# Four conditioning tiles of the second norm loaded into spare parts of the arena, ahead of the FFN tiles

## The chip, the core and the metric

The kernel runs on one core of a Trainium2 chip. The metric is the device time of one execution in microseconds (us). Times of engines and transfers come from the hardware profiler's trace of one execution.

## What is computed

Two layers of a diffusion trunk run on 128 context tokens and 128 latent tokens (below: the two token groups, g = 0 and g = 1), with a model width of 1024. The change touches layer 0, between its mixer and its feed-forward network (FFN):

```
p_sh1, p_sc1, p_g1, p_sh2, p_sc2, p_g2 = adaln(c_ctx, w_ada[layer], b_ada[layer])
s_sh1, s_sc1, s_g1, s_sh2, s_sc2, s_g2 = adaln(c, w_ada[layer], b_ada[layer])
...
yp, Cp, n_p, m_p = even_mixer(hp, *ev, C0, n0, m0)
...
xp = xp + p_g1 * yp
hp = modulate(rmsnorm(xp, norm2_g[layer]), p_sh2, p_sc2)
...
fp = swiglu(hp, ff_w1[i], ff_w3[i], ff_w2[i])
xp = xp + p_g2 * fp
```

`adaln` multiplies the conditioning vector by `w_ada` (1024 x 6144 for each layer) and cuts the result in six: shifts, scales and gates. Layer 1 is windowed attention and a mixture of eight experts, each with three matrices of the FFN's size.

## The kernel before

All work is ordered by hand: each engine has one written program, and semaphores tie the programs together. ACT is ScalarE, DVE is VectorE, PE is TensorE, POOL is GpSimd; SP is SyncE, which only issues loads.

**The stream of tiles.** Every weight matrix is cut into tiles of 128 x 2048 floats (1 MiB, two loads of 512 KB). The list `stream` sets the order in which SP issues them. A tile goes to the next of `RAW` = 4 slots of `raw`, and SP first waits (`tile_free`) until the tile that held the slot before is used up. Four tiles, `APART`, don't take part in this ring: they go to parts of `arena`, a large buffer whose parts change their use from stage to stage. SP works through the list strictly in order.

There are two sorts of tiles. A *split* tile is copied by ACT into a high part (`high_of`, L564), DVE takes the rest as a low part (`low_of`, L571), and PE multiplies both with the split inputs. An *adaLN* tile (`ada_half(i)`) is multiplied raw by PE with the conditioning vectors: four narrow products, whose sums are needed much later, in layer 1. `put_ada(16)` and `put_ada(17)` are the four half tiles 32 to 35.

**From the mixer to the FFN.** PE runs the out projection (tiles OUT[0] to OUT[3], `out_proj`). In this time ACT writes the gate rows to memory (L991, `gate_rows`), POOL waits for that write and loads them back, spread over all partitions (L819, two loads of 512 KB into `Gb`), and DVE multiplies the projection by them and adds to the residual (L1464 and L1465, four pieces; between the second and the third it takes the low parts of FF[0] and FF[1]). Then come norm 2 (`norm_rows`, L1421), PE's transposes of the normed rows (`turn_rows(2)`, L2087, eight for each token group), the modulation by ACT (L974) and DVE (L1440), the split of the inputs (L1448), and the FFN's first product (`wide`). ACT and DVE need the transposes of both token groups for the first half of the inputs.

Between the out projection and the FFN, PE does half tiles 32 to 34, the transposes, half tile 35 and four products that nobody reads (`idle_products`). FFN tiles are numbered in the order A0, B0, A1, B1, W0, A2, ...: FF[0] and FF[1] are A0 and B0.

Of the kernel before, what the change touches and what calls it, by code (L numbers as in the profile page):

```python
# [124 lines left out]
def trunk(nc, a, o):  # L125

    with ExitStack() as ctx:
# [5 lines left out]
        def sem(name):  # L133
            return ctx.enter_context(nc.semaphore(name))
# [70 lines left out]
        def ar(at, n):  # L205
            return arena[:, at:at + n]
# [66 lines left out]
        apart_l = [sem(f"ld_apart{i}") for i in range(4)]  # L273
# [83 lines left out]
        iz_ok = sem("hyena_gated")  # L357
# [77 lines left out]
        stream, ada_half_of, IN, AD = [], [], [], {}  # L435

        def put_ada_half(i):

            m = i // 2
            AD[i] = len(stream)  # L440
            stream.append(halves(a["w_ada"][m // NB], 512 * (m % NB))[i % 2])
            ada_half_of.append(i)

        def put_ada(i):

            put_ada_half(2 * i)
            put_ada_half(2 * i + 1)

        def put(tiles, t):

            tiles.append(len(stream))
            stream.append(t)
            ada_half_of.append(None)
# [24 lines left out]
        for t in halves(a["ev_w_out"][0], 0) + halves(a["ev_w_out"][0], 512):  # L478
            put(OUT, t)

        def order(n_chunks):
            for c in range(n_chunks):
                yield "A", c
                yield "B", c
                if c:
                    yield "W", c - 1
            yield "W", n_chunks - 1

        APART_AT = {9: 39, 14: 40, 19: 42, 24: 45}
        for j, kind_chunk in enumerate(order(NCH)):  # L490
            if j == 2:
                put_ada(16)
                put_ada(17)
            if j in APART_AT:
                put_ada_half(APART_AT[j])
            put(FF, kind_chunk)
# [19 lines left out]
        def sp_of(n):  # L516

            return n_split_before[n] if n < MOE0 else n - n_ada_before[MOE0]

        APART = {AD[h]: c for h, c in zip(APART_AT.values(), (0, 2048, 5632, 14080))}  # L520
        ring = [n for n in range(MOE0) if n not in APART]

        def raw_turn(n):

            return n - sum(m < n for m in APART)

        def tile_free(eng, n):

            if n < MOE0 and ada_half_of[n] is not None:
                eng.wait_ge(ada_used, ada_half_of[n] + 1)  # L530
            else:
                eng.wait_ge(lo_ok, sp_of(n) + 1)
# [5 lines left out]
        def raw_slot(n):  # L538

            if n < MOE0:  # L540
                if n in APART:
                    return ar(APART[n], 2048), apart_l[list(APART).index(n)], 32
                s, fills = raw_turn(n) % RAW, raw_turn(n) // RAW + 1
            else:
                s = (n - MOE0) % RAWX
                fills = (n - MOE0) // RAWX + 1
                if s < RAW:
                    s = (len(ring) + s) % RAW
                    fills += len(range(s, len(ring), RAW))
            place = raw[:, s, :] if s < RAW else ar(2048 * (s - RAW), 2048)  # L550
            return place, slot[s], 32 * fills
# [135 lines left out]
        @block.sync  # L687
        def _(sp):
            def load_rows(n, src):

                k, w = src.shape[1] // 2, src.shape[2]
                place, filled, _ = raw_slot(n)
                for h in range(2):
                    sp.dma_start(place[:, k * w * h:k * w * (h + 1)].rearrange("p (k n) -> p k n", k=k),  # L694
                                 src[:, k * h:k * (h + 1), :]).then_inc(filled, 16)

            def load(n, kind, c, w1, w3, w2):

                place, filled, _ = raw_slot(n)
                cols_, rows_ = slice(TW * c, TW * c + TW), slice(HALFK * (kind == "B"), HALFK * (kind == "B") + HALFK)  # L700
                if kind == "W":
                    for i in range(2):
                        sp.dma_start(place[:, D * i:D * i + D], w2(2 * c + i)).then_inc(filled, 16)
                else:
                    t = place.rearrange("p (k n) -> p k n", k=HALFK)
                    sp.dma_start(t[:, :, 0:TW], w1(rows_, cols_)).then_inc(filled, 16)
                    sp.dma_start(t[:, :, TW:2 * TW], w3(rows_, cols_)).then_inc(filled, 16)

            w1 = a["ff_w1"][0].rearrange("(k p) n -> p k n", p=P)
            w3 = a["ff_w3"][0].rearrange("(k p) n -> p k n", p=P)  # L710
            w2 = a["ff_w2"][0].rearrange("(j p) n -> p j n", p=P)
            for n, src in enumerate(stream):
                if n in APART:
                    sp.wait_ge(used, sp_of(FF[0]) + 1)
                    sp.wait_ge(stored_st, STATE_STORES)
                elif raw_turn(n) >= RAW:
                    tile_free(sp, ring[raw_turn(n) - RAW])
                if n in FF:
                    load(n, *src, lambda r, n: w1[:, r, n], lambda r, n: w3[:, r, n], lambda i: w2[:, i, :])
                else:  # L720
                    load_rows(n, src)
            e1 = a["moe_w1"][0].rearrange("e (k p) n -> e p k n", p=P)
            e3 = a["moe_w3"][0].rearrange("e (k p) n -> e p k n", p=P)
            e2 = a["moe_w2"][0].rearrange("e (j p) n -> e p j n", p=P)

            def experts(r):
                f = experts_of(r)
                for n, (kind, t) in enumerate(order(f[3])):
                    e, c = t // NCH, t % NCH
                    if r == 0 and n < RAW:  # L730
                        tile_free(sp, ring[n - RAW])
                    elif r == 0 and n < RAWX:

                        sp.wait_ge(used, sp_of(AOUT[0]) + 1)
                        sp.wait_ge(stored_kv, 32)
                    else:
                        sp.wait_ge(lo_ok, n_split(f, n - RAWX))
                    load(f[2] + n, kind, c, lambda r, n: e1[e, :, r, n], lambda r, n: e3[e, :, r, n],
                         lambda i: e2[e, :, i, :])

            experts(0)
            sp.wait_ge(r_ok, 1)
            crowded = sp.value_load(flag[0:1, 0:1], min_val=0, max_val=1)
            with sp.If(crowded > 0):
                experts(1)
                sp.wait_ge(stored, 16 * 8)

            sp.wait_ge(stored_st, STATE_STORES)
            sp.wait_ge(stored_n, 16 * NDIR)
            sp.wait_ge(stored_kv, 32)  # L750
            sp.wait_ge(stored, 16 * 4)
# [1275 lines left out]
        def _(eng):  # L2027
# [16 lines left out]
            def ada_half(i):  # L2044

                n, m = AD[i], i // 2
                p = phase_of(m)
                first, last = (i == 2 * PHASES[p][0]), (i == 2 * PHASES[p][1] - 1)
                row = 2 * (m - PHASES[p][0])
                place, filled, count = raw_slot(n)  # L2050
                eng.wait_ge(filled, count)
                if first and p == 1:
                    eng.wait_ge(ada_stg, 1)
                if first and p == 2:
                    eng.wait_ge(gt_r, 1)
                w = place.rearrange("p (k n) -> p k n", k=HALFK)
                for kk in range(HALFK):
                    k = HALFK * (i % 2) + kk
                    ins = mm(bank[PHASE_BANKS[p]][32 * kk:32 * kk + 32, :], condz[:, k, 30 - row:62 - row], w[:, kk, :], first, last)
                ins.then_inc(ada_used, 1)  # L2060
# [20 lines left out]
            def turn_half(s, g):  # L2081

                eng.wait_ge(rows_ok, 2 * s + g + 1)
                for q in (2 * g, 2 * g + 1):
                    for j in range(4):
                        c = 512 * (q % 2) + P * j
                        ins = pe.transpose(bank[4 + q][:, P * j:P * j + P], xn[:, g, c:c + P], ident)  # L2087
                    ins.then_inc(turned, 1)

            def turn_rows(s):  # L2090

                for g in range(G):
                    turn_half(s, g)
# [103 lines left out]
            for f in range(2):  # L2197
                for g in range(G):
                    c = ROWS * (G * f + g)
# [223 lines left out]

            ada(16)
            ada_half(34)
            turn_rows(2)
            eng.wait_ge(ro_t, 4)
            ada_half(35)
            idle_products(0, 4)
            for c in range(NCH):  # L2430
                wide(FFN0, c, 0)
# [66 lines left out]
            for v in range(KV):  # L2498
# [7 lines left out]
                for q in range(3):  # L2506
                    n = 3 * v + q
# [4 lines left out]
                    for j in range(4):  # L2512
                        i = 4 * q + j
# [39 lines left out]
            for q in range(4):  # L2553
                h, g = q // 2, q % 2
# [129 lines left out]
```

## Time and profile before

| | |
|---|---|
| three runs | 1338.31, 1340.74, 1340.79 us; median 1340.74 |
| profiled execution, its own time | 1338.81 us |
| its span in the trace | 1337.0 us |
| TensorE busy | 1286.3 us (96%) |
| VectorE busy | 1017.7 us (76%) |
| ScalarE busy | 826.8 us (62%) |
| read from memory | 404.09 MB |
| chain that ended last | PE 82%, DVE 7%, DMA 6%, ACT 3% |

The span runs from the first to the last instruction of the trace. A share is busy time over the span. The chain is followed back from the last instruction, at each step to what released it.

### The profile page before, as it was taken

To read this page: it belongs to the slowest core of one execution; us is meant where nothing else is said; L and a number is where in the kernel's file an instruction comes from. 1 tells how busy PE (TensorE), PEld (TensorE's weight loads), DVE (VectorE), ACT (ScalarE), POOL (GpSimd) and SP (SyncE) were. 2 spreads that over 40 slices of the span, in tenths; PEclk is the share of its full clock that TensorE was granted. 3 is DMA by queue.
4 is the path that set the end of the run, shared out by engine and by line. 5 is a ranking of instruction groups with operands and counts; after the bars stand their busy time and mean duration, and the time that the engine had idled before them with its cause. 6 is when DMAs were issued, how large, how long until landed. Compare 5 with 4: busy or idle time off the path is not lost.

```text
span 1337.0 us, 16115 instructions
## 1 busy us (share of the span) xinstructions
PE 1286.3 (96%) x6217; PEld 1016.1 (76%) x6217; DVE 1017.7 (76%) x978; ACT 826.8 (62%) x962; POOL 88.9 (7%) x94
## 2 busy tenths in 40 slices
PE   5999998999999989999999999999999999999986
PEld 1676656788886777788888888888888888888875
DVE  0584787544446864689898888898888898888897
ACT  2444364544445374677777777777777777777763
POOL 1102100000001000000000000000000000000282
PEclk9999999999999999899999999999999999999999
DMA  9979979866656654499999999999999999999992
GB/s 349 343 268 288 354 233 301 298 217 218 218 182 216 201 166 151 157 319 372 372 379 367 354 379 376 375 377 358 368 378 377 378 375 346 379 378 375 386 371 84
DMA packets 291189, 413.89 MB, mean 310 GB/s; under 512 B 15533, under 2 KB 223688, under 8 KB 291044
## 3 DMA queue, kind: packets, MB, share of 16 engines
q1 hardware_dynamic: 282048, 391.23, 84.0%
q0 software_dynamic: 5520, 17.36, 4.0%
q10 hardware_dynamic: 3540, 4.21, 0.9%
q8 instruction: 51, 0.84, 0.3%
q14 instruction: 30, 0.25, 0.0%
HBM read 404.09 MB, written 5.55 MB: 306 GB/s over the span
## 4 chain that ended last, share of the span: by engine, by line
PE 82%; DVE 7%; DMA 6%; ACT 3%; issue 1%; SPq 1%; POOL 0%; DVEq 0%; ACTq 0%
PE bank L2031 79%; DMA raw<-in_w_ada 3%; DVE w_lo L571 3%; PE bank L2387 2%; DMA raw<-in_ev_w_in 1%; ACT w_hi L564 1%; PE bank L2087 1%; ACT arena L1258 1%; SPq L694 1%; DMA raw<-in_moe_w 1%; DMA Gb<-gate_rows 0%; DVE sml L1801 0%; DVE arena L1381 0%; DMA gate_rows<-stage 0%; DVE x L1728 0%
## 5 line engine op out<-in xcount | busy, mean ns | idle before, releaser
L571 DVE TENSOR_TENSOR w_lo<-raw,w_hi 128x2048 fp32r<-128x2048 f32 (+1 forms) x238 | 548.2, 2305 | 152.9 <-ACT w_hi L564 143.1
L564 ACT CAST w_hi<-raw 128x2048 fp32r<-128x2048 f32 (+1 forms) x238 | 451.7, 1899 | 118.1 <-PE bank L2031 75.5
L2031 PE MATMUL bank<-w_hi,x_hi 128*128 128x512 f32 x1072 | 429.7, 401 | 4.7 <-DVE w_lo L571 2.5
L2031 PE MATMUL bank<-w_hi,x_lo 128*128 128x512 f32 x1072 | 419.1, 391 | 0.0
L2031 PE MATMUL bank<-w_lo,x_hi 128*128 128x512 f32 x1072 | 417.5, 389 | 0.0
L2031 PEld LDWEIGHTS bank<-w_hi,x_hi 128*128 128x128 f32 x1072 | 201.4, 188 | 48.4 <-issue 5.5
L2031 PEld LDWEIGHTS bank<-w_hi,x_lo 128*128 128x128 f32 x1072 | 201.2, 188 | 44.4
L2031 PEld LDWEIGHTS bank<-w_lo,x_hi 128*128 128x128 f32 x1072 | 201.9, 188 | 38.7 <-issue 0.2
L571 DVE TENSOR_TENSOR w_lo<-arena,w_hi 128x2048 fp32r<-128x2048 f32 x88 | 203.7, 2314 | 32.8 <-ACT w_hi L564 32.4
L564 ACT CAST w_hi<-arena 128x2048 fp32r<-128x2048 f32 x88 | 168.6, 1916 | 29.5 <-PE bank L2031 28.9
L2031 PE MATMUL bank<-w_hi,g_hi 128*128 128x512 f32 x440 | 172.5, 392 | 6.5 <-DVE g_lo L1683 6.5
L2031 PE MATMUL bank<-w_lo,g_hi 128*128 128x512 f32 x440 | 171.7, 390 | 0.0
L2031 PE MATMUL bank<-w_hi,g_lo 128*128 128x512 f32 x440 | 138.8, 391 | 0.0
L1010 ACT CAST g_hi<-bank 128x256 fp32r<-128x256 f32 x110 | 40.0, 374 | 132.3 <-PE bank L2387 132.3
L2031 PEld LDWEIGHTS bank<-w_hi,g_hi 128*128 128x128 f32 x440 | 82.9, 188 | 26.4 <-issue 7.4
L2031 PEld LDWEIGHTS bank<-w_hi,g_lo 128*128 128x128 f32 x440 | 82.9, 188 | 17.4
L2031 PEld LDWEIGHTS bank<-w_lo,g_hi 128*128 128x128 f32 x440 | 82.9, 188 | 16.9
L1003 ACT ACTIVATE arena<-bank 128x256 f32<-128x256 f32 x110 | 41.1, 384 | 83.6 <-PE bank L2031 83.6
L1683 DVE TENSOR_TENSOR g_lo<-bank,g_hi 128x256 fp32r<-128x256 f32 x110 | 45.0, 417 | 26.7 <-ACT g_hi L1010 26.6
L2031 PE MATMUL bank<-raw,condz 128*32 128x512 f32 x352 | 49.7, 666 | 11.6 <-DMA raw<-in_w_ada 11.2
L1677 DVE TENSOR_TENSOR arena<-arena,bank 128x256 f32<-128x256 f32 x110 | 44.6, 414 | 12.9 <-ACT arena L1003 12.9
L855 POOL DMA_DIRECT2D expert_rows<-arena x7 | 3.8, 536 | 672.6 <-ACT arena L1023 672.6
(314 smaller groups left out, 914.1 us busy)
## 6 DMA issues: line engine op xcount, KB each, us to landing
raw<-in_moe_w SPq DMA_DIRECT2D x352, 512.0 KB, 6.1
arena<-in_moe_w SPq DMA_DIRECT2D x176, 512.0 KB, 6.1
raw<-in_w_ada SPq DMA_DIRECT2D x88, 512.0 KB, 6.7
raw<-in_ff_w SPq DMA_DIRECT2D x66, 512.0 KB, 4.5
raw<-in_ev_w_in SPq DMA_DIRECT2D x28, 512.0 KB, 7.9
raw<-in_at_w_qkv SPq DMA_DIRECT2D x12, 512.0 KB, 5.2
raw<-in_ev_w_out SPq DMA_DIRECT2D x8, 512.0 KB, 4.7
Gb<-gate_rows POOLq DMA_DIRECT2D x8, 512.0 KB, 5.3
```

The source lines that it names most:

```text
L564: nc.scalar.copy(w_hi[t % SPL][:, c], place[:, c]).then_inc(hi_ok, 1)
L571: nc.vector.tensor_tensor(w_lo[t % SPL][:, c], raw_slot(n)[0][:, c], w_hi[t % SPL][:, c].bitcast(F32), ALU.subtract).then_inc(lo_ok, 1)
L694: sp.dma_start(place[:, k * w * h:k * w * (h + 1)].rearrange("p (k n) -> p k n", k=k), src[:, k * h:k * (h + 1), :]).then_inc(filled, 16)
L855: gp.dma_start(expert_rows[T * e:T * e + T, :], rows_out).then_inc(y_w, 16)
L1003: sc.activation(sa[b], up[:, 0:TW], ACT.Silu).then_inc(h_sa, 1)
L1010: sc.copy(g_hi[:, b, :], turn).then_inc(gh_ok, 1)
L1258: ins = sc.activation(Pb[v % 2][:, P * i:P * i + P], bank[b + part][:, P * h:P * h + P], ACT.Exp, bias=sml[:, 64 + at:65 + at], scale=AHD ...
L1677: v_.tensor_tensor(grow[b], sa[b], up[:, TW:2 * TW], ALU.mult).then_inc(h_g, 1)
L1683: v_.tensor_tensor(g_lo[:, b, :], turn, g_hi[:, b, :].bitcast(F32), ALU.subtract).then_inc(gl_ok, 1)
L2031: return pe.matmul(out, lhsT, rhs, start=start, stop=stop)
L2087: ins = pe.transpose(bank[4 + q][:, P * j:P * j + P], xn[:, g, c:c + P], ident)
L2387: ins = pe.transpose(turn[:, P * j:P * j + P], grow[b][:, P * j:P * j + P], ident)
```

## The change

Half tiles 32 to 35 stand in the stream right behind OUT[3], ahead of FF[0], and not behind FF[1]. They no longer go through the ring of four slots but to four parts of `arena` (columns 0, 2048, 7680 and 9728) that held the mixer's values; SP waits for the mixer's last gate on DVE (`iz_ok`, hyena_gated, 4) ahead of them. The semaphores of the other four apart tiles count on for them. On PE the transposes of the first token group come ahead of half tile 35, those of the second behind it, and the wait for the residual (`ro_t`) comes behind both.

```
+        put_ada(16)
+        put_ada(17)
+
         def order(n_chunks):
...
         for j, kind_chunk in enumerate(order(NCH)):
-            if j == 2:
-                put_ada(16)
-                put_ada(17)
             if j in APART_AT:
...
-        APART = {AD[h]: c for h, c in zip(APART_AT.values(), (0, 2048, 5632, 14080))}
+        EARLY = [AD[h] for h in range(32, 36)]
+        APART = dict(zip(EARLY, (0, 2048, 7680, 9728)))
+        APART.update((AD[h], c) for h, c in zip(APART_AT.values(), (0, 2048, 5632, 14080)))
...
                 if n in APART:
-                    return ar(APART[n], 2048), apart_l[list(APART).index(n)], 32
+                    i = list(APART).index(n)
+                    return ar(APART[n], 2048), apart_l[i % 4], 32 * (i // 4 + 1)
...
             for n, src in enumerate(stream):
-                if n in APART:
+                if n in EARLY:
+                    sp.wait_ge(iz_ok, 4)
+                elif n in APART:
                     sp.wait_ge(used, sp_of(FF[0]) + 1)
...
             ada(16)
             ada_half(34)
-            turn_rows(2)
+            turn_half(2, 0)
+            ada_half(35)
+            turn_half(2, 1)
             eng.wait_ge(ro_t, 4)
-            ada_half(35)
             idle_products(0, 4)
```

How the change moves SP's loads. Both lists begin with the eight loads of OUT[0] to OUT[3] (`in_ev_w_out`); `in_w_ada` are the half tiles, `in_ff_w1` and `in_ff_w3` the two loads of one FFN tile. Before:

```order
L694 DMA raw<-in_ev_w_out 128x2x512 x8
L706 DMA raw<-in_ff_w1 128x4x256
L707 DMA raw<-in_ff_w3 128x4x256
L706 DMA raw<-in_ff_w1 128x4x256
L707 DMA raw<-in_ff_w3 128x4x256
L694 DMA raw<-in_w_ada 128x2x512 x8
```

After:

```order
L697 DMA raw<-in_ev_w_out 128x2x512 x8
L697 DMA arena<-in_w_ada 128x2x512 x8
L709 DMA raw<-in_ff_w1 128x4x256
L710 DMA raw<-in_ff_w3 128x4x256
L709 DMA raw<-in_ff_w1 128x4x256
L710 DMA raw<-in_ff_w3 128x4x256
```

The eight loads of the four half tiles have moved past the four loads of FF[0] and FF[1], and their place is the arena.

How the change moves PE's work between the out projection and the FFN, with the semaphores that it waits for (`rows_ready`: normed rows of one token group; `slot..._filled`, `ld_apart...`: the landing of a half tile; `input_low_parts`: the split inputs of the FFN). Before:

```order
L2031 MATMUL bank<-raw,condz 32x512 [waits slot3_filled]
L2031 MATMUL bank<-raw,condz 32x512 x3
L2087 MATMUL bank<-cst,xn 128x128 [waits rows_ready]
L2087 MATMUL bank<-cst,xn 128x128 x7
L2087 MATMUL bank<-cst,xn 128x128 [waits rows_ready]
L2087 MATMUL bank<-cst,xn 128x128 x7
L2031 MATMUL bank<-raw,condz 32x512 [waits slot0_filled,out_projection_taken]
L2031 MATMUL bank<-raw,condz 32x512 x3
L2031 MATMUL bank<-ident_r 128x512 x4
L2031 MATMUL bank<-w_hi,x_hi 128x512 [waits input_low_parts,weight_low_parts]
```

After:

```order
L2036 MATMUL bank<-arena,condz 32x512 [waits ld_apart2]
L2036 MATMUL bank<-arena,condz 32x512 x3
L2092 MATMUL bank<-cst,xn 128x128 [waits rows_ready]
L2092 MATMUL bank<-cst,xn 128x128 x7
L2036 MATMUL bank<-arena,condz 32x512 [waits ld_apart3]
L2036 MATMUL bank<-arena,condz 32x512 x3
L2092 MATMUL bank<-cst,xn 128x128 [waits rows_ready]
L2092 MATMUL bank<-cst,xn 128x128 x7
L2036 MATMUL bank<-ident_r 128x512 [waits out_projection_taken]
L2036 MATMUL bank<-ident_r 128x512 x3
L2036 MATMUL bank<-w_hi,x_hi 128x512 [waits input_low_parts,weight_low_parts]
```

The half tile that stood behind all sixteen transposes now stands between the two token groups, and the products read the arena. The programs of DVE, ACT and POOL have the same rows as before.

## Rows read from the trace of the kernel before

**Rows 1.** PE by time, 197 to 235.3: start, us, instruction, [idle before <-releaser].

```profile
197.59 2.02 PE L2087 MATMUL bank<-cst,xn 128*128 128x128 f32 x16
...
223.62 1.92 PE L2031 MATMUL bank<-raw,condz 128*32 128x512 f32 x16
228.44 1.06 PE L2031 MATMUL bank<-raw,condz 128*32 128x512 f32 x8 [2.89 <-DMA raw<-in_w_ada]
229.44 3.30 PE L2087 MATMUL bank<-cst,xn 128*128 128x128 f32 x16
232.67 1.34 PE L2031 MATMUL bank<-raw,condz 128*32 128x512 f32 x8
234.97 0.40 PE L2031 MATMUL bank<-w_hi,x_hi 128*128 128x512 f32 x1
```

**Rows 2.** Windows: length; busy PE, PEld, DVE, ACT, POOL; PEclk, DMA share, GB/s.

```profile
210.60:212.00 1.40, 1.40 (x8) 1.15 (x7) 1.40 (x1) 1.21 (x1) 0.91 (x2) 1.00 0.00 0
230.00:233.30 3.30, 3.30 (x17) 2.54 (x19) 1.37 (x5) 2.12 (x5) 0.00 (x0) 0.50 1.08 362
237.70:240.50 2.80, 2.80 (x14) 2.32 (x13) 1.99 (x1) 0.71 (x1) 0.98 (x2) 1.00 1.06 358
260.00:420.00 160.00, 158.72 (x719) 131.10 (x718) 78.50 (x66) 63.16 (x67) 0.00 (x0) 1.00 0.63 210
570.00:1310.00 740.00, 735.88 (x3351) 605.08 (x3349) 666.94 (x484) 551.30 (x469) 47.76 (x23) 1.00 1.05 370
```

**Rows 3.** DVE by time, 214 to 234.

```profile
216.87 0.69 DVE L1464 TENSOR_TENSOR arena<-bank,Gb 128x512 f32<-128x512 f32 x1 [2.33 <-DMA Gb<-gate_rows]
219.53 4.49 DVE L571 TENSOR_TENSOR w_lo<-raw,w_hi 128x2048 fp32r<-128x2048 f32 x2
226.78 0.75 DVE L1421 TENSOR_SCALAR xn<-x,rstd 128x1024 f32<-128x1024 f32 x1
227.98 0.75 DVE L1421 TENSOR_SCALAR xn<-x,rstd 128x1024 f32<-128x1024 f32 x1
231.93 1.37 DVE L1440 TENSOR_SCALAR Gb<-bank,sca,modc 128x128 f32<-128x128 f32 x4 [3.19 <-PE bank L2087]
```

**Rows 4.** Issues of SP, ACT and POOL by time, and ACT's copy of FF[1].

```profile
197.72 0.88 SPq L694 DMA_DIRECT2D raw<-in_ev_w_out  x2
...
207.69 0.32 ACTq L991 DMA_DIRECT2D gate_rows<-stage  x1
...
218.35 1.91 ACT L564 CAST w_hi<-raw 128x2048 fp32r<-128x2048 f32 x1 [3.53 <-PE bank L2031]
...
211.09 1.14 POOL L819 DMA_DIRECT2D Gb<-gate_rows  x2 [50.44 <-DMA gate_rows<-stage]
```

**Rows 5.** DMA issues at 207.70 and at 211.70: KB, us to landing.

```profile
gate_rows<-stage ACTq DMA_DIRECT2D x1, 16.0 KB, 3.1
Gb<-gate_rows POOLq DMA_DIRECT2D x1, 512.0 KB, 5.2
```

**Rows 6.** The second load of later `Gb` pairs: issues at 238.2 and at 553.2.

```profile
Gb<-gate_rows POOLq DMA_DIRECT2D x1, 512.0 KB, 7.3
Gb<-gate_rows POOLq DMA_DIRECT2D x1, 512.0 KB, 6.7
```

**Rows 7.** DMA issues at 449.80 (two), 457.90 and 512.80.

```profile
raw<-in_w_ada SPq DMA_DIRECT2D x1, 512.0 KB, 6.1
out_v<-arena ACTq DMA_DIRECT2D x1, 128.0 KB, 6.0
out_k<-arena ACTq DMA_DIRECT2D x1, 128.0 KB, 4.7
gate_rows<-stage ACTq DMA_DIRECT2D x1, 16.0 KB, 1.4
```

**Rows 8.** DMA issues at 2.70, both under way in the same instant.

```profile
raw<-in_w_ada SPq DMA_DIRECT2D x1, 512.0 KB, 10.7
x<-in_x_sample ACTq DMA_DIRECT2D x1, 512.0 KB, 8.9
```

## The prediction

> **What bounds the kernel now.** I read the windows first, for what becomes of a shift. In the experts' stretch PE works 735.88 of 740 us, in the FFN 158.72 of 160 [rows 2]: behind the first FFN product nothing waits long enough to swallow or return a few microseconds. So the change is worth what it moves that product, which starts at 234.97 [rows 1].
>
> Then PE by time. The out projection ends at about 223.6; half tiles 32 and 33 take 1.92 us, PE stands 2.89 us for the landing of half tile 34, and only then come its products (1.06 us) and the transposes, from 229.44 [rows 1]. The hole looks like the prize. But what else has to be ready at 229.44? DVE by time answers: its first gating (L1464) waited for `Gb` until 216.87, and from there it has work until the second token group's normed rows are out, at 227.98 + 0.75 = 228.73, that is 11.86 us; those of the first group are out at 226.78 + 0.75 = 227.53 [rows 3]. The transposes of the second group could thus start at most 0.7 us earlier. The hole lies almost wholly beside a longer path: gate rows written by ACT at 207.69, 3.1 us to land, loaded by POOL from 211.09, the second load 5.2 us under way, then DVE's 11.86 us [rows 3 to 5]. Whether that path keeps its length is the question.
>
> The granted clock belongs here too: after the hole it was 0.50 (1.2 instead of 2.4 GHz) from 230.0 to 233.3 [rows 2], and sixteen transposes took 3.30 us where an earlier sixteen at full clock took 2.02 [rows 1].
>
> **The change part by part.** Nothing is added: eight loads, the products of four half tiles and sixteen transposes stay as many as they were. What moves are 4.2 MB of loads.
>
> *Loads ahead.* OUT[3] is issued at 197.72 [rows 4], and the mixer's last gate, for which SP now waits, ends right after that. So the half tiles follow OUT[3] at once and FF[0] and FF[1] follow them, and the DMA engines have a backlog from there on. Half tiles 32 to 35 are five tiles' loads (5.24 MB with OUT[3]) behind 197.72; at 362 GB/s, as in a stretch full of loads [rows 2], that is 14.5 us, and with 1.4 us for a transfer's fixed part (the 16 KB write on idle engines [rows 7]) they are there at about 213.6. PE wants them from 223.6 on. The hole of 2.89 us closes; that the change would not do what it says can be left out.
>
> *Gate rows and `Gb` inside the backlog.* Before, the DMA engines moved nothing from 210.6 to 212.0 [rows 2], just as POOL issued its loads. Now SP's queue is full there: with 362 GB/s the seven tiles OUT[3] to FF[1] keep it busy for 20.3 us from 197.72, until 218 at the earliest. The write of 16 KB landed in 1.4 us on idle engines, in 3.1 here, beside the end of FF[1]; writes of 128 KB behind loads of SP took 4.7 and 6.0 [rows 5, 7]. I take 4.6 for it, near the 4.7: +1.5 us, with 3.1 and 6.0 as ends (0 to +2.9). The second `Gb` load took 5.2 us on empty engines [rows 5], and 7.3 and 6.7 where SP's loads were landing (358 GB/s beside the first of them) [rows 2, 6]; a load of the same size on ACT's queue in a long backlog took 8.9 [rows 8]. I take 7.3: +2.1 us (ends +1.5 to +3.7). Together `Gb` is there 3.6 us later (1.5 to 6.6). All that stands behind it goes with it: DVE's wait for `Gb` stands ahead of the low parts of FF[0] and FF[1], of the other two pieces, of the norm, and ACT and PE wait for those.
>
> *FF[1].* It now stands behind 4.2 MB. Eight MiB (the seven tiles and the `Gb` pair) at 362 GB/s are 23.2 us from 197.72, with the fixed 1.4 it lands at 222.3; ACT's high part takes 1.91 [rows 4], so DVE could start its low part at 224.2, where it started at 219.53 + 2.25 = 221.8 (half of the pair's 4.49 us) [rows 3]. That is +2.4 us: a floor under the delay, hidden as long as `Gb` costs 3.6.
>
> *PE's order.* Counted with `Gb` unmoved, the first group's transposes start at 227.6. At full clock eight take 1.0 us, half tile 35 takes 0.96 (half of 1.92), the first four of the second group 0.5: DVE's modulation, which waits for these, could start at 230.2 and not at 231.93: 1.7 us gained. At half clock the three take 1.65 (half of 3.30), 1.9 and 0.8 us: 232.0, nothing gained, since half tile 35 now stands ahead of the second group. Which clock? PE now stands from 226.5 (half tile 34 done) until 227.6 + 3.6 = 231.2, 4.7 us, longer than the 2.89 us that a clock of 0.50 followed. I take 0.6, nearer to the half clock; ends 0 and 1.7.
>
> *The FFN's first products.* Before, the clock was back ahead of them. Should the low stretch of 3.3 us now fall on them, it would cost up to 1.65 us. I take 0, since the transposes and half tile 35 keep PE at work for the 4 us ahead of them; end +1.65.
>
> Sum: +1.5 + 2.1 - 0.6 + 0 = +3.0 us. The ends add up to -0.2 and +8.3. Against the profiled execution's 1338.81 us that makes 1341.8; the runs' median, 1340.74, is 1.93 above that execution, and there it makes 1343.7. About 0.2% (2.7 us) is what a measurement of this kernel can tell from no change, so the forecast stands close to that bound.
>
> **How the queues share the engines.** The sum hangs on how a small write of ACT gets past SP's loads, and the rows say two things. At 449.80 a write of ACT landed 6.0 us after its issue, as an SP load issued at the same time did (6.1) [rows 7]: as if all were served in the order of issue. At 2.70 an ACT load and an SP load were being issued in the same instant, and the ACT load took 8.9 us, the SP load 10.7 [rows 8]: ACT's overtook. By the first, the gate write waits for all seven tiles and lands about 20.3 + 1.4 us behind 197.72, at 219.4; then FF[2], FF[3] and the pair itself (3.15 MB, 8.7 us) put `Gb` at 228.1 or later, +11.3 us against 216.87. By the second, it waits for what is under way, as my sum has it. The Trainium skill, "DMA: Bandwidth & Descriptors", section "Queues, rings and completion order", states that each DMA engine goes round the queues that have work and changes between them at packets: by it the write waits for one packet, not for a backlog, which is the sum of +3.0 and not the +11.3. Rows 8 agree with it, the rows at 449.80 don't show it. I give the strict order a small chance.
>
> **The rivals.**
> - *`Gb` is hardly late* (not slower). Should the POOL and ACT queues be served ahead of SP's and FF[1] come in time, only the hole and its clock are left: -1.7 us, 1339.0. It decides if the delay stays under 1.7 us. For it: 3.1 us for the write were already taken beside SP's loads. Against it: both later `Gb` pairs, 1.5 and 2.1 us longer, and FF[1]'s floor of 2.4.
> - *FF[1] sets the delay.* If `Gb` loses less than 2.4 us, FF[1] is the last to come, PE stands shorter and keeps its clock: +2.4 - 1.7 = +0.7, 1341.4: no change that can be told.
> - *Strict order.* +11.3 and no gain from PE at the half clock: 1352.0.
>
> **How the numbers follow.** The forecast gets 0.46, the first rival 0.10, the second 0.28, strict order 0.12, what I don't see 0.04. The forecast's own range is 1341 to 1347, and 0.32 of its 0.46 lie above the bound of 0.2%. Slower: 0.32 + 0.12 + 0.03 = 0.47. Faster needs 2.7 us, more than the whole gain, so part of the first rival and of the unseen: 0.07. Within: 0.46. The range for 8 in 10 reaches from the first rival to near the upper end of the sum and leaves out strict order: 1338.9 to 1348.0. The time is the forecast's, 1343.7.
>
> **What would show it.** In the profile after, the wait of 2.89 us for a half tile is gone. Right: the gate write takes over 4 us, the second `Gb` load about 7, DVE's first gating starts near 220.5, PE stands before the first transposes for some 4 to 5 us for normed rows, the granted clock is low there, the first FFN product starts near 238, and the stretch from there to the end is as long as before. Wrong: the write lands in 3 us and `Gb` in 5 (first rival); DVE waits for the high part of FF[1] (second); the write lands only with FF[1] (third). A low clock in the FFN's first products, or experts that wait for loads, would be costs that I don't count.

## The result and the profile after

The changed kernel takes 1343.63 us (median of 8 runs, 1342.46 to 1346.95); the kernel before, run beside it, 1340.76 (8 runs, 1338.31 to 1341.74). The ratio is 1.0023, 95% interval 1.0013 to 1.0033: slower by 1.7 to 4.4 us. The profiled execution took 1343.56 us, its span is 1341.8 (before 1338.81 and 1337.0).

PE by time in the kernel after, to be laid beside [rows 1]: start, us, instruction, [idle before <-releaser].

```profile
224.15 2.78 PE L2036 MATMUL bank<-arena,condz 128*32 128x512 f32 x24
231.88 1.97 PE L2092 MATMUL bank<-cst,xn 128*128 128x128 f32 x8 [4.95 <-DVE xn L1426]
233.77 1.94 PE L2036 MATMUL bank<-arena,condz 128*32 128x512 f32 x8
235.64 1.60 PE L2092 MATMUL bank<-cst,xn 128*128 128x128 f32 x8
237.00 1.17 PE L2036 MATMUL bank<-ident_r 128*128 128x512 f32 x4
239.69 0.47 PE L2036 MATMUL bank<-w_hi,x_hi 128*128 128x512 f32 x1 [1.52 <-DVE x_lo L1453]
```

The wait of 2.89 us for half tile 34 is gone: half tiles 32 to 34 run in one piece of 2.78 us. In its place PE stands 4.95 us for the normed rows. From the start of half tile 32 to the first FFN product it was 234.97 - 223.62 = 11.35 us; it is 239.69 - 224.15 = 15.54. This stretch, called the *passage* below, has lost 4.19 us. Another 0.53 us were lost ahead of it, where nothing was changed, and behind it nothing: from the product to the end it was 1337.0 - 234.97 = 1102.0 us, and is 1341.8 - 239.69 = 1102.1.

The chain that ended last, followed through the passage of the kernel after: start, us, what.

```profile
208.21 4.42 DMA gate_rows<-stage
212.63 0.28 issue
212.92 0.58 POOL Gb L824
213.50 7.63 DMA Gb<-gate_rows
221.13 0.03 issue
221.15 0.70 DVE arena L1469
...
231.07 0.76 DVE xn L1426
231.83 0.04 issue
231.88 1.97 PE bank L2092 x8
233.84 1.87 PE bank L2036 x8
235.71 1.06 PE bank L2092 x4
236.77 0.03 issue
236.80 1.38 DVE Gb L1445 x4
```

Read it from the top. The gate write takes 4.42 us where it took 3.1, the second `Gb` load 7.63 where it took 5.2 [rows 5]. From the write's issue to the first gating it is 12.94 us instead of 216.87 - 207.69 = 9.18: 3.76 us more. What DVE does then is as long as before, up to the first group's rows. Then the chain runs through PE: eight transposes, half tile 35, four transposes of the second group, 4.90 us together, before DVE's modulation can start.

DVE by time in the kernel after, for [rows 3]:

```profile
221.15 0.69 DVE L1469 TENSOR_TENSOR arena<-bank,Gb 128x512 f32<-128x512 f32 x1 [6.09 <-DMA Gb<-gate_rows]
223.81 4.49 DVE L574 TENSOR_TENSOR w_lo<-raw,w_hi 128x2048 fp32r<-128x2048 f32 x2
232.27 0.75 DVE L1426 TENSOR_SCALAR xn<-x,rstd 128x1024 f32<-128x1024 f32 x1
236.80 1.37 DVE L1445 TENSOR_SCALAR Gb<-bank,sca,modc 128x128 f32<-128x128 f32 x4 [3.77 <-PE bank L2092]
```

The low parts of FF[0] and FF[1] follow without a wait, although FF[1] is late too. ACT by time shows how little is left there:

```profile
221.06 1.91 ACT L567 CAST w_hi<-raw 128x2048 fp32r<-128x2048 f32 x1 [8.72 <-DMA raw<-in_ff_w]
224.07 1.90 ACT L567 CAST w_hi<-raw 128x2048 fp32r<-128x2048 f32 x1 [1.10 <-DMA raw<-in_ff_w]
```

FF[1] is there at 224.07, its high part at 225.97; DVE takes it in the second half of the pair that starts at 223.81, near 226.06. By these times FF[1] would have held DVE up almost as long if `Gb` had not been late.

Windows of the kernel after, columns as in [rows 2]:

```profile
59.30:66.10 6.80, 6.24 (x28) 4.58 (x29) 2.49 (x5) 3.34 (x4) 0.00 (x0) 0.50 1.06 374
230.00:236.80 6.80, 4.92 (x22) 2.93 (x23) 2.67 (x7) 3.88 (x11) 0.00 (x0) 0.51 0.71 259
260.00:420.00 160.00, 160.00 (x724) 132.44 (x723) 80.82 (x67) 64.25 (x67) 0.00 (x0) 1.00 0.63 211
570.00:1310.00 740.00, 736.14 (x3351) 605.96 (x3350) 663.74 (x481) 550.80 (x467) 43.08 (x22) 1.00 1.05 369
```

The granted clock is at half for 6.8 us of the passage (3.3 before) and full again when the FFN begins. FFN and experts are as full as they were. A second low stretch at 59.3, which the execution before did not have, is most likely the 0.5 us lost ahead of the passage: PE is 0.25 us ahead of the kernel before at 57.43, 0.96 behind at 77.05, and 0.53 of that is left at half tile 32.

### The profile page after: what moved, and what is told of

The parts are those of the page before. It is cut to its first block, busy times and chain, and to the rows that moved or that the text cites. A ratio compares the mean times of both kernels' runs of the same rounds, so it can differ in the third digit from the quotient of the medians.

```text
span 1341.8 us, 16114 instructions
## 1 busy us (share of the span) xinstructions
PE 1288.1 (96%) x6217; PEld 1018.1 (76%) x6217; DVE 1018.7 (76%) x978; ACT 827.0 (62%) x962; POOL 89.0 (7%) x94
## 4 chain that ended last, share of the span: by engine, by line
PE 83%; DVE 7%; DMA 5%; ACT 2%; SPq 1%; issue 1%; POOL 0%; DVEq 0%; ACTq 0%
PE bank L2036 80%; DVE w_lo L574 2%; DMA raw<-in_w_ada 2%; PE bank L2392 2%; PE bank L2092 1%; ACT w_hi L567 1%; ACT arena L1263 1%; DMA raw<-in_ev_w_in 1%; DMA raw<-in_moe_w 1%; DMA Gb<-gate_rows 1%; DMA raw<-in_at_w_out 1%; SPq L697 0%; SPq L710 0%; DMA gate_rows<-stage 0%; DVE x L1470 0%
## 5 line engine op out<-in xcount | busy, mean ns | idle before, releaser
L2036 PE MATMUL bank<-raw,condz 128*32 128x512 f32 x320 | 46.2, 681 | 8.1 <-DMA raw<-in_w_ada 7.8
```

What stands on the lines that cost most here:

```text
L2036: return pe.matmul(out, lhsT, rhs, start=start, stop=stop)
```

## The experiments

Two theories went in. **A:** `Gb` comes late because its write and its loads run while SP's loads land, and the delay is `Gb`'s. **B:** half tile 35, now between the two token groups and at half clock, carries a good part of the loss. All runs stand in one table, each with the points of its one profile and the median of 12 runs (before and after: 8, before again: 1; the ratio is to the kernel before on the same chip); "2+2" means two half tiles ahead of FF[0] and two held back until `Gb` has landed. *Gate to gating* is the first gating's start less the gate write's issue, *rows to product* the first FFN product's start less the end of the second group's rows, *passage* as above. Clock: granted, 230.0 to 236.8.

| kernel | half tile 32 | gate write | gating | rows out | product | gate to gating | rows to product | passage | clock | median us, ratio to before [95%] |
|---|---|---|---|---|---|---|---|---|---|---|
| before | 223.62 | 207.69 | 216.87 | 228.73 | 234.97 | 9.18 | 6.24 | 11.35 | 0.76 | 1340.76 |
| before again | 224.94 | 209.01 | 219.16 | 231.03 | 236.52 | 10.15 | 5.49 | 11.58 | 1.00 | 1340.33 |
| after | 224.15 | 208.21 | 221.15 | 233.02 | 239.69 | 12.94 | 6.67 | 15.54 | 0.51 | 1343.63, 1.0023 [1.0013, 1.0033] |
| after, old order | 224.94 | 209.00 | 223.05 | 234.92 | 239.53 | 14.05 | 4.61 | 14.59 | 0.51 | 1343.17, 1.0011 [0.9999, 1.0024] |
| after, filled | 224.46 | 208.52 | 222.37 | 234.23 | 238.69 | 13.85 | 4.46 | 14.23 | 1.00 | 1342.29, 1.0006 [0.9994, 1.0017] |
| after, both | 223.69 | 207.75 | 220.64 | 232.51 | 236.16 | 12.89 | 3.65 | 12.47 | 1.00 | 1340.05, 1.0000 [0.9974, 1.0027] |
| 34, 35 late | 223.72 | 207.79 | 219.78 | 231.65 | 237.58 | 11.99 | 5.93 | 13.86 | 0.75 | 1340.55, 1.0005 [0.9987, 1.0022] |
| 2+2, new order | 222.83 | 206.90 | 218.03 | 229.90 | 234.36 | 11.13 | 4.46 | 11.53 | 1.00 | 1340.80, 0.9997 [0.9985, 1.0008] |
| 2+2, old order | 223.11 | 207.17 | 218.07 | 229.94 | 233.59 | 10.90 | 3.65 | 10.48 | 1.00 | 1338.19, 0.9987 [0.9977, 0.9996] |
| the same again | 224.56 | 208.62 | 219.26 | 231.13 | 235.74 | 10.64 | 4.61 | 11.18 | 0.78 | 1339.67, 0.9986 [0.9967, 1.0005] |
| 2+2, no wait | 222.99 | 207.05 | 220.42 | 232.29 | 236.90 | 13.37 | 4.61 | 13.91 | 0.75 | 1341.46, 1.0000 [0.9983, 1.0016] |
| 0+4, old order | 223.28 | 207.34 | 216.53 | 228.40 | 237.20 | 9.19 | 8.80 | 13.92 | 0.60 | 1341.78, 1.0021 [1.0005, 1.0038] |
| 1+3, old order | 224.46 | 208.53 | 219.19 | 231.06 | 237.76 | 10.66 | 6.70 | 13.30 | 0.75 | 1340.23, 0.9985 [0.9959, 1.0012] |
| 3+1, old order | 224.82 | 208.89 | 221.73 | 233.60 | 238.47 | 12.84 | 4.87 | 13.65 | 0.51 | 1341.00, 0.9998 [0.9970, 1.0026] |

Half tile 32 starts between 222.8 and 224.9, in work that no kernel here changes: single executions differ by 2 us before they reach the place, and the intervals are 1.3 to 3.8 us to either side. The profiled execution is not always a typical one either: in four kernels (after, old order; after, filled; 34, 35 late; 1+3) it took 2.8 to 6.3 us more than its kernel's median, most of it behind the product, where the profiles take between 1101.7 and 1107.4 us. So single terms are read from the passage, each from one execution, and the times are used only where an interval leaves 1 out. At this size the medians don't follow the passages: 1+3 has 0.9985 with a passage of 13.30 us.

### PE's order and the clock

**The order alone** (after, old order). The loads stay as changed.

```
-            turn_half(2, 0)
-            ada_half(35)
-            turn_half(2, 1)
+            turn_rows(2)
             eng.wait_ge(ro_t, 4)
+            ada_half(35)
             idle_products(0, 4)
```

> The loads as changed (all four half tiles ahead of FF[0]), PE's order as before (sixteen transposes, then half tile 35). Theory A, the delay is that of Gb: DVE's first gating stays near 221.1 and the second group's rows near 233.0; by the distance of before from these rows to DVE's modulation (3.2 us, against 3.8 now) the modulation starts near 236.2 and the first FFN product near 239.1: 1343.0, no change that can be told from 1343.6. Theory B, half tile 35 between the two groups at half clock is a large part of the loss: the modulation starts its 1.94 us earlier, near 234.9, the FFN product near 237.7: 1341.6.

PE by time in this kernel:

```profile
233.78 3.37 PE L2092 MATMUL bank<-cst,xn 128*128 128x128 f32 x16 [6.05 <-DVE xn L1426]
237.07 1.06 PE L2036 MATMUL bank<-arena,condz 128*32 128x512 f32 x8
239.53 0.47 PE L2036 MATMUL bank<-w_hi,x_hi 128*128 128x512 f32 x1 [0.26 <-DVE x_lo L1453]
```

The clock was as low as in the changed kernel (0.51), and still the product came 4.61 us behind the rows, not 6.67: with half tile 35 out of the way 2.06 us are saved. That is B's size; A's 0.6 is refuted. The passage shows only half of it, because `Gb` came 1.1 us later still in this execution (14.05 against 12.94). The median is 0.5 us lower than the changed kernel's, which can't be told from nothing and is nearer to A's 1343.0 than to B's 1341.6; whether `Gb` was as late in the other runs is not known.

**The hole filled** (after, filled). Twenty products that nobody reads, into a bank that DVE has emptied:

```
             ada_half(34)
+            eng.wait_ge(ro_t, 2)
+            idle_products(0, 20)
             turn_half(2, 0)
```

> The changed kernel with twenty more products that nobody reads (about 4.6 us at full clock) between half tile 34 and the first transposes, so that PE hardly stands there. If the low clock after the wait carries a part of the loss: granted clock 1.00 from 230 to 237, eight transposes in about 1.0 instead of 1.97 us, half tile 35 in 1.0 instead of 1.94, the modulation near 234.4 instead of 236.8, the FFN product near 237.3: 1341.2. If it is Gb's lateness alone: the modulation stays near 236.5 and the time near 1343.6.

PE by time in this kernel:

```profile
227.17 4.83 PE L2036 MATMUL bank<-ident_r 128*128 128x512 f32 x20
233.09 1.09 PE L2092 MATMUL bank<-cst,xn 128*128 128x128 f32 x8 [1.09 <-DVE xn L1426]
234.11 1.07 PE L2036 MATMUL bank<-arena,condz 128*32 128x512 f32 x8
235.11 1.09 PE L2092 MATMUL bank<-cst,xn 128*128 128x128 f32 x8
```

PE stands 1.09 us instead of 4.95, the clock stays at 1.00, and the first eight transposes and half tile 35 take little more than half: rows to product 4.46 us. With the new order the low clock cost 6.67 - 4.46 = 2.21 us. The median, 1342.29, lies between the two that were expected.

**Both** (after, both: the two edits together).

> The loads as changed, PE's order as before and the twenty products that nobody reads as well. If order and clock add up: from the second group's rows to the first FFN product 3.8 us (6.7 in the changed kernel, 4.6 with the order alone, 4.5 with the filling alone), about 1341.5. If they are two cures of the same loss: 4.5 and 1342.3. In both cases the first gating stays near 222, and what is left over 1340.7 is Gb's delay.

PE by time in this kernel:

```profile
231.37 2.30 PE L2092 MATMUL bank<-cst,xn 128*128 128x128 f32 x16
233.59 1.07 PE L2036 MATMUL bank<-arena,condz 128*32 128x512 f32 x8
236.16 0.47 PE L2036 MATMUL bank<-w_hi,x_hi 128*128 128x512 f32 x1 [0.38 <-DVE x_lo L1453]
```

3.65 us from rows to product, near the 3.8 of the first expectation. Even so the two cures overlap (6.67 - 2.06 - 2.21 would be 2.40): the order is worth 2.06 us at half clock and 0.81 at full, the clock 2.21 with the new order and 0.96 with the old. With both, the passage is 3.07 us shorter than in the changed kernel, although `Gb` is as late (12.89 us): what `Gb` takes is left (with FF[1] close behind it), what PE adds can be had back without touching a load. The median, 1340.05, is below both that were expected.

### `Gb` and the loads beside it

**34 and 35 late.** Half tiles 32 and 33 go through the ring as before; 34 and 35 have arena parts, with this wait ahead of them:

```
+        EARLY = [AD[h] for h in range(34, 36)]
+        APART = dict(zip(EARLY, (7680, 9728)))
...
                 if n in EARLY:
                     sp.wait_ge(iz_ok, 4)
+                    sp.wait_ge(gb_l, 32)
```

> Half tiles 32 and 33 go through the ring behind FF[1] as before; 34 and 35 have arena parts and are issued once both Gb loads have landed; PE's order as changed. Theory A: the gate write takes 3.1 us and the second Gb load 5.2 again, the first gating starts near 217, the second group's rows near 228.8; half tile 34 lands by 226, so that the hole of 2.9 us is gone or under 0.5; the modulation starts between 230.2 (full clock) and 232.0 (half clock), the time is 1339.0 to 1340.8, below the changed kernel's by 2.8 to 4.6. Theory B, the new order with half tile 35 between the groups carries the loss wherever the loads are: 1341.5 or more.

In the profile both theories missed: the gating starts at 219.78, although the loads up to there were those of the kernel before. The median, 1340.55, is in A's range; the profiled execution took 6.3 us more. Issues of POOL and SP by time in this kernel:

```profile
211.92 1.15 POOL L825 DMA_DIRECT2D Gb<-gate_rows  x2 [50.85 <-DMA gate_rows<-stage]
212.46 3.16 SPq L697 DMA_DIRECT2D raw<-in_w_ada  x4
```

Its DMA issues at 212.51: KB, us to landing.

```profile
raw<-in_w_ada SPq DMA_DIRECT2D x1, 512.0 KB, 5.5
Gb<-gate_rows POOLq DMA_DIRECT2D x1, 512.0 KB, 7.3
```

Half tile 32 was issued between the two `Gb` loads, and the second took 7.3 us. In the profile of before POOL's pair was out at 211.09 + 1.14 = 212.23 [rows 4] and that load took 5.2 [rows 5]. The write took 3.9 us here instead of 3.1, and that was enough for the pair to meet the next load of SP.

**Before again**, the kernel before without an edit, asks if its profile was typical.

> The kernel before once more, one look. If its profiled execution was typical in the transfers: the gate write 3.1 us, the second Gb load 5.2, the first gating near 216.9. If Gb's time varies from run to run there too, as in the run with two half tiles behind Gb, whose loads up to there were those of before: a second Gb load of 6 to 7 us and the first gating 1 to 3 us later.

In between: the gate write 3.4 us, the second load 5.9, gate to gating 10.15. SP by time here: half tile 32 came 0.99 us behind POOL's first issue, at 212.69, and so beside its second.

```profile
213.68 2.57 SPq L694 DMA_DIRECT2D raw<-in_w_ada  x3
```

So the kernel before runs this race as well, and its profile shows the good side of it. It pays little for it: with one us more of `Gb`, and the clock full this time, the passage is 0.23 us longer.

**Two and two**, with the new order:

```
         put_ada(16)
-        put_ada(17)
...
+            if j == 2:
+                put_ada(17)
...
                 if n in EARLY:
                     sp.wait_ge(iz_ok, 4)
+                    if n in EARLY[2:]:
+                        sp.wait_ge(gb_l, 32)
```

> Half of the dose: half tiles 32 and 33 in the arena ahead of FF[0], 34 and 35 in the arena behind FF[1] and only once Gb has landed; PE's order as changed. Theory A, the delay of Gb grows with the backlog: five MiB less two stand behind OUT[3] until about 212 instead of 218; the gate write still takes about 4.4 us, the second Gb load about 5.2 to 6: the first gating near 218.4, half way between 216.9 and 221.1, and the time near 1341.5 or, with the hole gone and the clock up, 1340. If any backlog at the gate write costs the whole delay, the first gating stays near 221 and the time near 1343.6.

The gating starts at 218.03, between the two values, as A has it: the write took 5.3 us, but the second load only 5.0, though FF[1] landed 2.7 us behind POOL's issue.

**Two and two, old order** (`turn_rows(2)`, then half tile 35, as above).

> As the run with two half tiles ahead of FF[0] and two behind Gb, with PE's order of before. If half tile 35 costs its place between the two token groups at full clock as well: the second group's rows to DVE's modulation 0.8 us instead of 1.57, the first FFN product 0.8 earlier, near 1340.0. If its place matters only at half clock: 1340.8.

PE by time in this kernel:

```profile
225.89 1.06 PE L2039 MATMUL bank<-arena,condz 128*32 128x512 f32 x8 [0.86 <-DMA arena<-in_w_ada]
228.80 2.30 PE L2095 MATMUL bank<-cst,xn 128*128 128x128 f32 x16 [1.84 <-DVE xn L1429]
233.59 0.47 PE L2039 MATMUL bank<-w_hi,x_hi 128*128 128x512 f32 x1 [0.38 <-DVE x_lo L1456]
```

DVE by time in it:

```profile
218.07 0.69 DVE L1472 TENSOR_TENSOR arena<-bank,Gb 128x512 f32<-128x512 f32 x1 [4.06 <-DMA Gb<-gate_rows]
230.70 1.37 DVE L1448 TENSOR_SCALAR Gb<-bank,sca,modc 128x128 f32<-128x128 f32 x4 [0.75 <-PE bank L2095]
```

No wait of PE is over 2 us, the clock stays full, rows to product is 3.65. The passage is 10.48 us, 0.87 less than before. The time, 1338.19, is below both that were expected (1340.0 and 1340.8) and 0.9987 of before, an interval that just leaves 1 out: the half tiles can come early, if SP leaves `Gb` alone.

**Two and two without SP's wait, and with it again.** The first drops the two lines with `EARLY[2:]`.

> Two half tiles ahead of FF[0], two behind FF[1], PE's order as before, but SP no longer holds the last two back until Gb has landed: they follow FF[1] at once. Theory A, Gb's delay comes from loads of SP that land beside it, wherever in the stream they stand: gate write 4.4 to 5.3 us, second Gb load 7 to 8 instead of 4.9, from the gate write's issue to the first gating 12.5 to 13.5 instead of 10.9, from half tile 32 to the first FFN product 12 to 13.5 instead of 10.5: 1340 to 1341.5. If it is the place of the half tiles in the stream and not the loads beside Gb: 10.9, 10.5 and 1338.2 as with the wait.

> Two half tiles ahead of FF[0], two behind Gb, PE's order as before, once more beside the run without SP's wait. If the gain of that version (1338.19, 0.9987 of before) is its own: 10.5 to 11 us from half tile 32 to the first FFN product, a second Gb load of 4.9, no low clock between 226 and 237, and 1338 to 1339.5. If it was chance: a product as late as that of the kernel before and 1340.7.

DMA issues of the kernel without the wait, at 207.05 (gate write) and at 212.90 (`Gb`):

```profile
gate_rows<-stage ACTq DMA_DIRECT2D x1, 16.0 KB, 4.8
...
raw<-in_ff_w SPq DMA_DIRECT2D x1, 512.0 KB, 14.2
Gb<-gate_rows POOLq DMA_DIRECT2D x1, 512.0 KB, 7.7
```

Same stream, same order on PE: without the wait the second `Gb` load takes 7.7 us, gate to gating 13.37, the passage 13.91; with it 5.1, 10.64 and 11.18. This is A by itself. The repeated version is 0.9986 of before, an interval that just reaches 1; half tile 34 landed late in it (PE waited 2.00 us), and a low clock that I had not expected cost it 0.96 in rows to product.

**None, one and three ahead**, the rest held back for `Gb`, old order; k is 0, 1 and 3, and the half tiles from 32 + k on stand at `j == 2`:

```
+                    if n in EARLY[k:]:
+                        sp.wait_ge(gb_l, 32)
```

> All four half tiles in the arena, but behind FF[1] in the stream and issued only once both Gb loads have landed; PE's order as before. Theory A, what decides is that Gb meets an empty queue: the gate write takes 3.1 to 3.9 us, the second Gb load 5.0 or less, the first gating starts between 216.5 and 217.5, the second group's rows are out by 228.4 to 229.4; half tile 34 lands at about 227, ahead of the first transposes; the first FFN product starts 4.5 us behind the rows, at 233 to 234 instead of 239.7 (234.97 in the kernel before): 1337.5 to 1340. Rival, the half tiles come too late so: PE waits for 34 or 35 as in the kernel before or longer, and the time is 1340.7 or more.

> Half tile 32 ahead of FF[0], 33 to 35 behind FF[1] and only once Gb has landed, all in the arena; PE's order as before. Theory A: FF[1] lands near 212.5 (210.4 with none ahead, 215.3 with two), the gate write takes 3.2 to 4.2 us, the second Gb load about 5, the first gating starts near 217; by the landings of the run with all four behind Gb, half tile 33 lands 5.3 us behind Gb, 34 8.6 and 35 13: 222, 225.3 and 229.7, all ahead of PE. The first FFN product starts 3.7 us behind the second group's rows (228.9), near 232.6, a us ahead of the run with two and two: 1337.2. Rival, the half tiles behind Gb come too late: PE waits for 34 or 35 by 2 us or more, the clock falls, and the time is 1339 or more.

> Half tiles 32 to 34 ahead of FF[0], 35 behind FF[1] and only once Gb has landed, all in the arena; PE's order as before. Theory A, Gb's delay grows with what SP's queue still holds when POOL issues its loads: FF[1] lands near 218 to 219, the gate write takes 4.4 to 5.3 us, the second Gb load 6 to 6.8 (4.9 with two ahead, 7.6 to 8.0 with four), the first gating near 219.5, PE stands some 3.5 us ahead of the transposes; the first FFN product between 234 (full clock) and 235.5 (half clock): 1339 to 1340.5. If the delay comes at once with any load landing beside Gb: the first gating near 221 and 1341.5.

PE by time: first the kernel with none ahead, then that with one.

```profile
229.51 1.93 PE L2037 MATMUL bank<-arena,condz 128*32 128x512 f32 x8 [3.29 <-DMA arena<-in_w_ada]
231.37 3.67 PE L2093 MATMUL bank<-cst,xn 128*128 128x128 f32 x16
```

```profile
228.39 1.06 PE L2041 MATMUL bank<-arena,condz 128*32 128x512 f32 x8 [2.86 <-DMA arena<-in_w_ada]
230.87 1.94 PE L2041 MATMUL bank<-arena,condz 128*32 128x512 f32 x8 [1.41 <-DMA arena<-in_w_ada]
```

With none ahead `Gb` is unhurt (9.19 us), and the rival is right all the same: half tile 34 is late by 3.29 us, the clock falls, and the kernel is slower than before (1.0021). With one ahead it is half tile 33 that comes late. With three, `Gb` is as late as with four (12.84), so it doesn't grow with the half tiles ahead as A had it. I had put half tile 34 of the first at 227 and the landings of the second at those of the first; both were too early. In the passages only two ahead lies between the two costs; the medians of one, two and three ahead can't be told apart.

The two parts of `Gb`'s delay don't grow together. The gate write takes 3.1 to 3.9 us in the four profiles with no half tile ahead, where only the end of FF[1] lands beside it, and 4.3 to 5.3 with one to four. The second `Gb` load takes 4.9 to 5.1 us with none to two ahead and SP held back, 7.2 with three and 7.6 to 8.0 with four or without the wait.

It is not enough for that delay that loads still land when POOL issues: with two ahead they did, for 2.5 to 2.8 us. What was moved per queue shows why. These are packets, MB and share of the engines in the 4.0 us behind POOL's issue, first in the kernel before, then in the kernel after (q0 is POOL's queue, q1 SP's, and no other queue moved anything):

```profile
q0 software_dynamic: 223, 0.85, 63.4%
q1 hardware_dynamic: 1416, 1.50, 108.6%
```

Before, the pair's first bytes moved 1.2 us behind POOL's issue; after, none moved for 4.0 us, while SP's loads had the engines to themselves. So `Gb` doesn't share the engines from the start here: it begins 2.8 us later, and its second load takes 2.4 us longer. With two ahead SP's loads were nearly through by the time that the pair begins in any case (0.41 MB in the first 1.2 us, 0.11 behind that), and cost it nothing.

## Why the prediction was right, and where it was not

- **The shift goes to the end one to one:** right for this pair; 1102.0 us behind the product before, 1102.1 after. That they agree to 0.1 is in part chance: the other profiles take 1101.7 to 1107.4.
- **The hole closes:** right.
- **Gate write +1.5, second `Gb` load +2.1, together 3.6:** right. Measured +1.3 and +2.4, together 3.76; the three other kernels with the same loads show 3.71, 4.67 and 4.87. The experiment without SP's wait shows the cause by itself. The way it comes about was other than the prediction's packets in turn: both transfers began late, the gate write's first packets 3.3 us behind its issue (1.7 before), the pair's 4.0 (1.2 before). And SP's queue went on past 218: with the half tiles out of the ring FF[2] was issued at 213.86, not at 225.31 as before.
- **FF[1] as a hidden floor:** right, with little to spare. I had it landing at 222.3 and hidden by 1.2 us; it landed at 224.05, and was hidden by 0.1. The rival that it sets the delay was nearer than its price said, and `Gb` and FF[1] now come late together: by these rows `Gb` alone, brought forward, would have gained next to nothing.
- **Strict order of the queues:** wrong. The gate write, issued at 208.21, landed at 212.63, while a load of SP that was issued at 207.08 took 14.0 us. So the write overtakes. The Trainium skill, "DMA: Bandwidth & Descriptors", section "Queues, rings and completion order", states that each DMA engine goes round the queues that have work and changes between them at packets; the run agrees in that the write passed the backlog, and doesn't show that it was served at the next packet, since it moved nothing for 3.3 us.
- **PE's order, a gain of 0.6 (ends 0 and 1.7): the step that failed.** From the second group's rows to the modulation it was 231.93 - 228.73 = 3.20 us and is 236.80 - 233.02 = 3.78: a loss of 0.58, outside the ends. I had priced the half-clock end at 1.65 + 1.9 + 0.8 = 4.35 us; the chain shows 1.97 + 1.87 + 1.06 = 4.90. The price came from the 3.30 us of sixteen transposes, which began at 229.44 while the clock was still full (0.88 granted from 229.44 to 230.0); sixteen that ran at half clock throughout took 3.67 (0+4). The full-clock end was off too: its terms add up to 230.06, a gain of 1.9 and not 1.7. And I took the kernel before as the measure of the old order, though its transposes had waited for the hole. Against the old order without a hole, half tile 35 between the groups costs 2.06 us at half clock and 0.81 at full: in neither case does it gain.
- **The clock low in the hole, not in the FFN:** right in place; the low stretch lasted 6.8 us, not the 3.3 of rows 2. The filled kernel shows it to be worth 2.21 us here. I had it inside the order's term and too small.

With the right size of that term the sum is 3.76 + 0.58 = 4.3, and the passage measured 4.19. Against the profiled execution of before that is what the trace shows: the product came at 239.69 and not near 238, 0.5 us of it lost ahead of the passage and 1.2 in PE's term, and that execution's 1343.56 us is 1.8 above the 1341.8 that the sum gave for it. That the median is nevertheless within 0.1 us of the forecast is in part luck: medians differ by 2.87 us, in an interval (1.7 to 4.4) that holds 3.0 as well as 4.2. One reason can be named: the kernel before doesn't always have the 9.18 us of its profile from the gate write to the first gating (10.15 in its second profile). How often is not known.

## What to carry to other kernels

Here a load that was moved ahead was not free, because something small ran beside it. In another kernel, look for the writes and loads that other engines have waited for in the gap that it fills, and hold the queue back for them. With PE's old order the same half tiles gave 1.0011 of before with all four ahead of `Gb` (an interval that holds 1) and 0.9987 and 0.9986 with two of them held back (only the first interval leaves 1 out); the passages, 14.59 us against 10.48 and 11.18, are clearer than the times. And a piece of PE work that is put between two halves of a chain is paid by that chain, at the clock that the wait ahead of it leaves: half tile 35 cost it 2.06 us at half clock and 0.81 at full.

## What was not expected of the hardware

- A transfer that is issued while another queue fills the engines moves nothing at first: `Gb`'s pair for 4.0 us (1.2 on idle engines), the gate write for 3.3.
- Less than a microsecond decides over two: the second `Gb` load took 5.2 us when SP's next load was issued behind POOL's pair, 5.9 when it fell into the pair's last issue, 7.3 when it fell between the two.
- The granted clock after a stand of PE is not the same each time. Stands of 2.89, 3.40 and 3.29 us, and one of 2.00 (the repeated 2+2), were followed by 0.50 for part of the passage, one of 3.06 (before again) by none. And it stood at 0.50 from 59.3 to 66.1 in the profile after, where PE was busy 6.24 of 6.8 us; in the profile before it did not.
